# Two f32 blocks on one core: the second block's attention goes by head pairs on array halves

## The chip, the cores and the metric

One core of a Trainium2 chip runs the whole program, in f32. TensorE multiplies, VectorE and ScalarE do what stands between the products, GpSimd and SyncE issue transfers. The metric is the device time of one execution in microseconds, the median of several.

## The reference

Two blocks run one after the other on 256 tokens of width 1024. The first has two layers with 16 experts each. The second, which the change concerns, has two layers of this form:

```
h = rmsnorm(x); proj = h @ w_in            # q, k, v: 24 heads of 64; then 3 gates of 1024
A, 12 heads: 3 groups (window, dilation) of 4 heads; softmax within a group,
             groups mixed by softmax over their log-sum-exp
B, 6 heads:  causal softmax over 256 keys
C, 6 heads:  stick breaking: a = exp(log sigmoid(z) + suffix sums of log sigmoid(-z))
merged = sum over A, B, C of sigmoid(gate) * (o @ w_out)
x = x + merged @ w_o;  x = x + relu(rmsnorm(x) @ w_up)**2 @ w_down
```

A head of A with its two partners of the other groups is one softmax over all their keys, divided once. The kernel computes it so: one row of scores over three heads, one maximum, one sum.

## The kernel before

The kernel is one program with a written stream of instructions per engine. In the second block a loop of two turns holds a layer. All banks of PSUM are given out in the order of a list of tickets (`_tickets`, line 230 on): eight banks in turn, and an engine that wants a bank waits until its last user has drained it. The weights come through a ring of six slots of 2 MB; each piece of 1024 columns is split by ScalarE into a high part and by VectorE into a low part, and TensorE makes three products (`split_piece`, line 1236).

The stage of the change lies between the projection (`qkv`) and the merge. It goes:

- Q and K are transposed on TensorE, 12 banks with four transposes each (`qkT`), and ScalarE copies all of them to SBUF.
- A and B make 20 units (`AB_UNITS`): a head index and a tile `t` of 128 queries. A unit has three kinds of work on TensorE: scores (`s`), transposes of P in blocks of 128x128 (`t`, three steps later), and the product of P transposed with V (`o`, five steps later). Its product holds P transposed as the weights and lets V's 64 columns stream.
- VectorE adds the mask and takes the maximum in one instruction (line 2312), scales it (2319), and at the end divides the unit's output by the sum (`weights_out`, lines 2052 and 2053). ScalarE takes the exponential with its sum (1731) and copies transposed blocks and outputs (1412).
- C makes 6 units (`stick_unit`): scores, `exp`, `ln`, softplus, suffix sums by products with a triangle of ones, `exp`, product with V. They stand between the others by `C_STEPS`.
- `b2_schedule` is the one order for all engines; lags differ slightly (`ATT_LAGS`, `ATT_LAGS_ACT`), and an engine takes its own kinds from it.
- The outputs lie with tokens in partitions (`b2_ocat`). TensorE transposes them (`ocat`, 16 transposes), ScalarE and VectorE split them from the banks, and the tokens kept for the gates and the first weight pieces are split behind the stage's last unit.
- Then the merge begins (`merge`, chunk 0, the first gate).

## Time and profile before

| | us |
|---|---|
| median of 3 runs (range) | 2422.63 (2421.67 to 2425.56) |
| the profiled execution | 2422.34 |
| its span | 2420.6 |
| TensorE busy | 2070.6 (86%) |
| VectorE busy | 994.1 (41%) |
| ScalarE busy | 760.4 (31%) |
| mean granted clock of TensorE | 0.939 of full |

The profiled execution's own time is its span and 1.7 us around it; sums are made against it. The page's slices of 60.5 us show TensorE at 9 or 8 tenths over most of the span and at 5 to 7 in the second expert layer, where the transfers stand at 9. The second block is the last 38% of the span, with transfers at 0 to 5 tenths. In the page's chain TensorE holds 62% and the ring's transfers 30%.

### The profile page before, as it was taken

What the parts mean: (1) busy time and instruction counts of PE and PEld (TensorE: products, weight loads), DVE (VectorE), ACT (ScalarE), POOL (GpSimd) and SP (SyncE); (2) the same over time, 40 slices, a digit from 0 to 9 for tenths busy, and PEclk for the clock granted to TensorE, in tenths of its full rate; (3) what the DMA queues carried; (4) which work ended last, traced back from release to release, by engine and by line L of the source; (5) the groups of instructions that cost most, each with busy time, mean ns of one, the idle gap of its engine ahead of it and who ended that gap; (6) DMA issues with size and microseconds to landing.
All of it is one profiled execution on the core that took longest, in us unless ns stands there. A gap on an engine that the chain in (4) does not pass through costs nothing.

```text
span 2420.6 us, 40801 instructions
## 1 busy us (share of the span) xinstructions
PE 2070.6 (86%) x16984; PEld 1581.7 (65%) x16984; DVE 994.1 (41%) x1971; ACT 760.4 (31%) x1361; POOL 7.2 (0%) x16
## 2 busy tenths in 40 slices
PE   5999898989897889756666657999999989998998
PEld 4777764545443667634443445887899878788997
DVE  3245531212221645401010105556666654756665
ACT  3235310000000535200000004565454444744444
POOL 0000000000000000000000000000000000000000
PEclk9999999999999989877787878999999989999999
DMA  9667159999999521599999997513544535055440
GB/s 400 252 270 326 36 226 428 428 427 427 427 428 428 239 90 50 215 427 426 426 426 427 425 427 303 184 61 142 207 174 178 200 145 193 17 179 212 174 174 18
DMA packets 45586, 643.96 MB, mean 266 GB/s; under 512 B 5168, under 2 KB 5440, under 8 KB 6496
## 3 DMA queue, kind: packets, MB, share of 16 engines
q1 hardware_dynamic: 44352, 637.14, 64.7%
q0 software_dynamic: 1056, 4.23, 0.4%
q8 instruction: 138, 2.26, 0.4%
q14 instruction: 40, 0.33, 0.0%
HBM read 640.30 MB, written 1.05 MB: 265 GB/s over the span
## 4 chain that ended last, share of the span: by engine, by line
PE 62%; DMA 30%; DVE 3%; ACT 2%; issue 2%; SPq 0%; DVEq 0%; ACTq 0%
PE bank L788 59%; DMA ring<-in_stream 30%; PE bank L796 3%; ACT arena L1412 1%; DVE tokens_low L1853 0%; ACT arena L1567 0%; DVE arena L2359 0%; DVE tokens_low L2251 0%; ACT weights_high L1412 0%; DVE weights_low L2251 0%; ACT arena L1444 0%; DVE x L1904 0%; DVE arena L2019 0%; ACT arena L1458 0%; ACT arena L1433 0%
## 5 line engine op out<-in xcount | busy, mean ns | idle before, releaser
L788 PE MATMUL bank<-ring,arena 128*32 128x128 f32 (+3 forms) x7736 | 628.7, 386 | 220.9 <-DMA ring<-in_stream 219.5
L788 PEld LDWEIGHTS bank<-ring,arena 128*32 128x32 f32 (+1 forms) x7736 | 368.7, 136 | 452.4 <-DMA ring<-in_stream 281.5
L2251 DVE TENSOR_TENSOR weights_low<-ring,weights_high 128x1024 fp32r<-128x1024 f32 (+2 forms) x288 | 343.3, 1195 | 292.5 <-ACT weights_high L1412 290.7
L1412 ACT ACTIVATE weights_high<-ring 128x1024 fp32r<-128x1024 f32 (+2 forms) x288 | 297.4, 1035 | 345.2 <-PE bank L788 343.4
L1412 ACT ACTIVATE arena<-bank 128x512 f32<-128x512 f32 (+6 forms) x303 | 129.7, 458 | 418.6 <-PE bank L796 299.7
L788 PE MATMUL bank<-arena 128*128 128x64 f32 (+6 forms) x1292 | 242.8, 337 | 12.0 <-DVE arena L2019 4.8
L788 PE MATMUL bank<-weights_high,tokens_high 128*128 128x512 f32 (+2 forms) x576 | 220.0, 382 | 7.0 <-DVE weights_low L2251 3.1
L788 PE MATMUL bank<-weights_low,tokens_high 128*128 128x512 f32 (+2 forms) x576 | 219.1, 380 | 0.0
L788 PE MATMUL bank<-weights_high,tokens_low 128*128 128x512 f32 (+2 forms) x576 | 218.9, 380 | 0.0
L2009 DVE TENSOR_TENSOR arena<-arena,bank 128x256 f32<-128x256 f32 (+1 forms) x64 | 22.7, 354 | 453.4 <-PE bank L788 453.4
L1537 ACT ACTIVATE arena<-bank 128x256 f32<-128x256 f32 (+1 forms) x64 | 21.1, 330 | 590.3 <-PE bank L788 590.3
L788 PEld LDWEIGHTS bank<-arena 128*128 128x128 f32 (+2 forms) x1292 | 170.0, 195 | 50.4 <-issue 34.6
L796 PE MATMUL bank<-base,arena 128*128 128x128 f32 (+2 forms) x880 | 149.1, 304 | 55.2 <-DVE arena L2248 19.7
L796 PEld LDWEIGHTS bank<-base,arena 128*128 128x128 f32 (+2 forms) x880 | 109.4, 153 | 128.7 <-issue 81.1
L2019 DVE TENSOR_TENSOR arena<-bank,arena 32x512 f32<-32x512 f32 (+1 forms) x128 | 70.9, 554 | 267.2 <-PE bank L788 265.9
L788 PE MATMUL bank<-tokens_high,weights_high 128*128 128x256 f32 x512 | 145.8, 285 | 0.0
L788 PE MATMUL bank<-tokens_high,weights_low 128*128 128x256 f32 x512 | 145.5, 284 | 0.0
L788 PE MATMUL bank<-tokens_low,weights_high 128*128 128x256 f32 x512 | 145.3, 284 | 0.0
L788 PEld LDWEIGHTS bank<-weights_high,tokens_high 128*128 128x128 f32 x576 | 109.5, 190 | 27.9 <-issue 5.2
L788 PE MATMUL bank<-weights_high,hidden_high 128*128 128x512 f32 x320 | 124.7, 390 | 0.0
L788 PE MATMUL bank<-weights_low,hidden_high 128*128 128x512 f32 x320 | 124.7, 390 | 0.0
L788 PE MATMUL bank<-weights_high,hidden_low 128*128 128x512 f32 x320 | 124.5, 389 | 0.0
(190 smaller groups left out, 2385.5 us busy)
## 6 DMA issues: line engine op xcount, KB each, us to landing
ring<-in_stream SPq DMA_DIRECT2D x302, 2048.0 KB, 23.2
x<-in_x_in SPq DMA_DIRECT2D x1, 2048.0 KB, 10.8
arena<-in_od_pack POOLq DMA_DIRECT2D x1, 1024.0 KB, 12.7
arena<-in_gains POOLq DMA_DIRECT2D x2, 512.0 KB, 5.9
out<-arena SPq DMA_DIRECT2D x1, 1024.0 KB, 4.0
arena<-in_b_masks POOLq DMA_DIRECT2D x1, 896.0 KB, 11.4
arena<-in_ev_pack POOLq DMA_DIRECT2D x1, 582.0 KB, 10.7
arena<-in_ev_pack POOLq DMA_DIRECT2D x1, 512.0 KB, 9.7
```

Source lines behind the costliest of these rows:

```text
L788: ins = pe.matmul(o, lhsT, rhs, start=start, stop=stop)
L796: ins = pe.transpose(o, in_, base[0:n, IDENT:IDENT + n])
L1412: ins = act.activation(o, i, ACT.Copy)
L1537: act.activation(moe_sil[:, c, 0:width], bank(moe, (g, e, f"a{c}"))[:, 0:width], ACT.Silu)\
L2009: dve.tensor_tensor(moe_g[:, c, 0:width], moe_sil[:, c, 0:width], bank(moe, (g, e, f"b{c}"))[:, 0:width], ALU.mult)\
L2019: ins = dve.tensor_tensor(moe_yst[rows_of, s, cols], bank(moe, (g, e, "y"))[at:at + CAP, 0:yw], bc[rows_of, s if streams == 2 else 1, cols ...
L2251: dve.tensor_tensor(dst, whole, high.bitcast(F32), ALU.subtract).then_inc(sig, 1)
```

## The change

A unit becomes a pair of heads that share a 128-row tile of Q and K transposed: one head in partitions 0 to 63, the other in 64 to 127. A has four units (a pair with one tile of queries), B three (a pair with both tiles of queries), C three pairs.

- Scores are issued in turn for the two heads, each head into its own bank.
- The exponentials have no division behind them at the output. VectorE divides P in SBUF by the sums (kind `n`) before TensorE transposes it. The transposes of each head wait for its `b2_weights`.
- The product holds V's 64 columns as the weights and streams P transposed, 128 columns; the two heads write to partitions 0 to 63 and 64 to 127 of one bank. What comes out is the output transposed, as the merge wants it. The transposes of `ocat` go; the split of the outputs is from SBUF (`split_outputs`), two pieces of 1024 columns.
- The copies of outputs are all ScalarE's. Half of the copies of Q and K go to VectorE.
- Lags are 2 for `t` and 3 for `o`, and VectorE's `n` is 1 behind `s`.
- The splits of tokens and of two weight pieces move into the end of the stage; tokens are split in the order 2, 3, 0, 1.
- Buffers lie elsewhere in the arena, and two new waits name several banks at once (`vacant_after`, `all_filled`).

Its core, first the order and TensorE's part (masks, tickets and buffers are left out):

```diff
+B2_ATT_LAGS = [("t", 2), ("s", 0), ("o", 3)]
+B2_ATT_LAGS_DVE = [("s", 0), ("n", 1), ("o", 3)]
+AB_UNITS = [("A", 0, 1), ("B", 0, None), ("A", 0, 0), ("B", 1, None), ("A", 1, 1), ("B", 2, None), ("A", 1, 0)]
+C_PAIRS = 3
...
-C_STEPS = [[("s", 2 * n), ("s", 2 * n + 1)] for n in range(3)] + [[("l", u) for u in C_UNITS], [("p", u) for u in C_UNITS] + [("c", 0)]]
-C_STEPS += [[("c", u + 1), ("o", u)] for u in range(5)] + [[("o", 5)]]
+C_STEPS = [[("s", j)] for j in range(C_PAIRS)] + [[("l", j) for j in range(C_PAIRS)], [("p", j) for j in range(C_PAIRS)] + [("c", 0)]]
+C_STEPS += [[("c", 1), ("o", 0)], [("c", 2), ("o", 1)], [("o", 2)]]
...
+            yield "ab", name, u
+        if i >= 1 and c_steps:
+            for name, j in c_steps.pop(0):
                 if name in c_kinds:
-                    for n in range(TT if name == "o" else 1):
-                        yield "c", name, u, n
+                    yield "c", name, j
...
+ATT_PIECES = 2
+TOKEN_ORDER = (2, 3, 0, 1)
...
+                def softmax_pair(kind, u):
                     unit = AB_UNITS[u]
-                    t = unit[2]
-                    per_bank = ab_keys_per_bank(*unit)
-                    b.vacant("ab", key)
-                    o = bank("ab", key)
+                    blocks = ab_blocks(unit)
+                    keys = b2_tickets("ab", kind, u)
                     if kind == "s":
...
-                            mm(o[:, at[0] * P:(at[-1] + 1) * P], b2_qt[r:r + 64, hd // 2, t * P:(t + 1) * P],
-                               b2_kt[r:r + 64, hd // 2, kts[0] * P:(kts[-1] + 1) * P], True, True,
-                               fills("ab", key) if q == len(heads) - 1 else None)
+                        b.vacant_after([("ab", key) for key in keys], columns_of(x[0] for x in blocks))
+                        for n, (first, end) in enumerate(ab_banks(unit)):
+                            at = first
+                            while at < end:
+                                pair, t, kt = blocks[at]
+                                kts = sum(x[0:2] == (pair, t) for x in blocks[at:end])
+                                for e in range(2):
+                                    key = (kind, u, e, n)
+                                    r = slice(64 * e, 64 * e + 64)
+                                    mm(bank("ab", key)[:, (at - first) * P:(at - first + kts) * P], b2_qt[r, pair, t * P:(t + 1) * P],
+                                       b2_kt[r, pair, kt * P:(kt + kts) * P], True, True, fills("ab", key) if at + kts == end else None)
+                                at += kts
                     elif kind == "t":
-                        if n == 0:
-                            pe.wait_ge(sem("b2_p"), i * len(AB_UNITS) + u + 1)
-                        for m in range(len(per_bank[n])):
-                            turn(o[:, m * P:(m + 1) * P], b2_s[:, u % S_BUFS, (4 * n + m) * P:(4 * n + m + 1) * P],
-                                 sig=fills("ab", key) if m == len(per_bank[n]) - 1 else None)
+                        for _, _, e, n in keys:
+                            key = (kind, u, e, n)
+                            first, end = ab_banks(unit)[n]
+                            if n == 0:
+                                pe.wait_ge(sem("b2_weights"), i * (2 * len(AB_UNITS)) + 2 * u + e + 1)
+                            b.vacant("ab", key)
+                            for m in range(first, end):
+                                turn(bank("ab", key)[:, (m - first) * P:(m - first + 1) * P], b2_s(unit)[:, e, m * P:(m + 1) * P],
+                                     sig=fills("ab", key) if m == end - 1 else None)
...
-                        for m, (hd, kt) in enumerate(keys):
-                            mm(o[:, 0:64], b2_pt[:, u % 2, m, :], b2_v[:, kt, hd * 64:(hd + 1) * 64], m == 0, m == len(keys) - 1,
-                               fills("ab", key) if m == len(keys) - 1 else None)
...
+                        done = [("ab", x) for x in b2_tickets("ab", "t", u)] + [("qkv", (8, 1))] * (u == 0)
+                        b.vacant_after([("ab", key) for key in keys], done)
+                        for r, (first, end) in enumerate(ab_rows(unit)):
+                            key = (kind, u, r)
+                            for m in range(first, end):
+                                pair, _, kt = blocks[m]
+                                for e in range(2):
+                                    hd = 2 * pair + e
+                                    mm(bank("ab", key)[64 * e:64 * e + 64, 0:P], b2_v[:, kt, hd * 64:(hd + 1) * 64], b2_pt(unit)[:, e, m, :],
+                                       m == first, m == end - 1, fills("ab", key) if m == end - 1 and e == 1 else None)
...
-                for which, kind, u, n in b2_schedule(ATT_LAGS):
-                    (softmax_unit if which == "ab" else stick_unit)(kind, u, n)
...
+                for which, kind, u in b2_schedule(B2_ATT_LAGS):
+                    (softmax_pair if which == "ab" else stick_pair)(kind, u)
```

ScalarE's outputs and token splits, then VectorE's division of P, its end of the stage and the split of the outputs:

```diff
+                    else:
+                        kind_at, j, t = unit
+                        for r, key in enumerate(b2_tickets("ab", kind, u)):
+                            b.filled("ab", key)
+                            tile, cols = (j, t) if kind_at == "A" else (2 + j, r)
+                            copy(b2_ocat[:, tile, cols * P:(cols + 1) * P], bank("ab", key)[:, 0:P], frees("ab", key))
+                        if u == len(AB_UNITS) - 3:
+
+                            b.filled("ab", b2_tickets("ab", "s", len(AB_UNITS) - 1)[-1])
+                            b.filled("c", ("s", C_PAIRS - 1, 1))
+                            act.wait_ge(sem("b2_tokens"), i * 4 + 4)
+                            for pair in TOKEN_ORDER[0:2]:
+                                split_tokens(pair)
...
+                    elif kind == "n":
+                        dve.wait_ge(sem("b2_p"), i * sum(AB_EVENTS) + AB_AT[u] + AB_EVENTS[u])
+                        steps.do(dve.reciprocal(rl[:, cols], l[:, cols]))
+                        for e in range(2):
+                            for (first, end), col in zip(ab_rows(unit), ab_columns(u, e)):
+                                p = s[:, e, first * P:end * P]
+                                ins = dve.tensor_scalar(p, p, rl[:, col:col + 1], None, ALU.mult)
+                            ins.then_inc(sem("b2_weights"), 1)
...
+                for which, kind, u in b2_schedule(B2_ATT_LAGS_DVE, "spc"):
+                    (softmax_pair if which == "ab" else stick_pair)(kind, u)
+
+                b.filled("ab", b2_tickets("ab", "t", len(AB_UNITS) - 2)[-1])
+                for pair in TOKEN_ORDER[0:2]:
+                    split_tokens(pair)
+                split_weights("merge", 0, 0)
+                b.filled("c", ("o", C_PAIRS - 1, 1))
+                for pair in TOKEN_ORDER[2:4]:
+                    split_tokens(pair)
+                b.filled("ab", b2_tickets("ab", "t", len(AB_UNITS) - 1)[-1])
+                split_weights("merge", 0, 1)
+
+                def split_outputs():
+                    for n in range(2):
+                        dve.wait_ge(sem("ocat_hi"), i * 2 + n + 1)
+                        half = slice(4 * n, 4 * n + 4)
+                        low_part(o_lo[:, half, :], b2_ocat[:, half, :], o_hi[:, half, :], sem("ocat_lo"))
+
```

The order of instructions at three places. In the rows, `drained`, `filled` are the semaphores of banks, `b2_p` is ScalarE's exponential, `b2_weights` VectorE's division, `c_weights` and `c_softplus` belong to the stick-breaking heads; `arena` is SBUF, `base` the identity.

TensorE, about the first transposes and outputs, before:

```order
L1294 REGISTER_ALU [waits drained2]
L796 MATMUL bank<-base,arena 128x128 [waits b2_p]
L796 MATMUL bank<-base,arena 128x128 x2
L788 MATMUL bank<-arena 128x64 [waits drained2,drained3]
L788 MATMUL bank<-arena 128x64 x2
L788 MATMUL bank<-arena 128x128 [waits drained4]
L788 MATMUL bank<-arena 128x128 x2
L1294 REGISTER_ALU [waits drained5]
L796 MATMUL bank<-base,arena 128x128 [waits b2_p]
```

TensorE, about the second unit's transposes, after:

```order
L1352 REGISTER_ALU
L852 MATMUL bank<-base,arena 128x128 [waits drained4,b2_weights]
L852 MATMUL bank<-base,arena 128x128 x3
L852 MATMUL bank<-base,arena 128x128 [waits drained5]
L852 MATMUL bank<-base,arena 128x128
L844 MATMUL bank<-arena 128x128 [waits drained5,drained4,drained0,drained7,drained6]
L844 MATMUL bank<-arena 128x128 x5
L602 REGISTER_ALU
L844 MATMUL bank<-arena 128x256 [waits drained3,drained1,drained0]
L844 MATMUL bank<-arena 128x256
L844 MATMUL bank<-arena 128x128 x2
L1352 REGISTER_ALU
```

Three transposes with their unit's three products now stand as six or four per head, each head with a wait for VectorE; the scores of a later unit and of a C pair follow behind that wait.

VectorE, at the end of a unit's maxima, before:

```order
L2310 MEMSET statistics 128x1 [waits filled1]
L2312 ISA arena,statistics<-bank,arena 128x256
L2312 ISA statistics 128x1
L2318 TENSOR_REDUCE statistics<-statistics 128x1 [waits drained1]
L597 REGISTER_ALU
L2319 TENSOR_SCALAR statistics<-statistics 128x1 [waits dve_step]
L2052 RECIPROCAL statistics<-statistics 128x1 [waits filled3]
L597 REGISTER_ALU
L2053 TENSOR_SCALAR arena<-bank,statistics 128x64 [waits dve_step]
```

VectorE, at the first division of P, after:

```order
L2417 RECIPROCAL statistics<-statistics 128x2 [waits b2_p]
L641 REGISTER_ALU
L2421 TENSOR_SCALAR arena<-arena,statistics 128x768 [waits dve_step]
L2421 TENSOR_SCALAR arena<-arena,statistics 128x768
L594 REGISTER_ALU
L2429 SCALAR_TENSOR_TENSOR arena<-bank,arena 128x384 [waits filled0]
L2429 SCALAR_TENSOR_TENSOR arena<-bank,arena 128x384 [waits filled1]
L2433 SCALAR_TENSOR_TENSOR arena<-arena 128x2x384 [waits drained1,drained0]
L2404 MEMSET statistics 128x1 [waits filled6]
L2405 ISA arena,statistics<-bank,arena 128x384
L2405 ISA statistics 128x1
L2404 MEMSET statistics 128x1 [waits filled7]
```

The reciprocal stood ahead of a scaling of 64 columns from a bank and now stands ahead of two of 768 columns in SBUF; the C pair and the next unit's maxima are queued behind.

ScalarE, at the end of the stage, before:

```order
L1412 ACTIVATE arena<-bank 128x256 [waits filled1,filled0]
L1412 ACTIVATE arena<-bank 128x64 [waits filled2]
L1412 ACTIVATE arena<-bank 128x64 [waits filled3]
L1767 REGISTER_ALU [waits filled1,filled6]
L1412 ACTIVATE tokens_high<-x 128x512 [waits b2_tokens]
L1412 ACTIVATE tokens_high<-x 128x512 x3
L1694 REGISTER_ALU [waits slot_loaded5,filled6]
L1412 ACTIVATE weights_high<-ring 128x1024 [waits piece_used]
L1694 REGISTER_ALU
L1412 ACTIVATE weights_high<-ring 128x1024 [waits piece_used]
L1412 ACTIVATE weights_high<-ring 128x1024 [waits filled5]
L1412 ACTIVATE hidden_high<-bank 128x512 [waits filled6]
```

ScalarE, at the end of the stage, after:

```order
L611 REGISTER_ALU [waits drained7]
L1827 ACTIVATE arena<-arena 128x2x384 [waits drained0]
L1469 ACTIVATE arena<-bank 128x128 [waits filled1]
L1469 ACTIVATE arena<-bank 128x128 [waits filled2]
L1469 ACTIVATE arena<-bank 128x384 [waits filled3,filled5]
L1469 ACTIVATE arena<-bank 128x384 [waits filled4]
L1751 REGISTER_ALU [waits slot_loaded5]
L1469 ACTIVATE weights_high<-ring 128x1024 [waits piece_used]
L1469 ACTIVATE arena<-bank 128x128 [waits filled5]
L1469 ACTIVATE arena<-bank 128x128 [waits filled6]
L1469 ACTIVATE arena<-bank 128x128 [waits filled7]
L594 REGISTER_ALU
```

The token splits and the first weight piece stood behind all copies; now they stand between them, behind the last C exponential.

## Rows read from the trace of the kernel before

**Rows 1.** Timeline, TensorE: start us, us, instruction and count [idle before <-releaser].
```profile
1580.52 5.40 PE L796 MATMUL bank<-base,arena 128*128 128x128 f32 x48
...
1587.29 0.90 PE L788 MATMUL bank<-arena 64*128 64x128 f32 x6 [1.37 <-ACT arena L1412]
...
1638.10 0.50 PE L788 MATMUL bank<-weights_high,tokens_high 128*128 128x512 f32 x1 [1.55 <-DVE weights_low L2251]
```

**Rows 2.** Stretches: the stage in both layers; busy us (instructions), clock, DMA.
```profile
1585.90:1638.10 52.20, 47.61 (x348) 41.06 (x347) 37.67 (x166) 40.17 (x107) 0.00 (x0) 1.00 0.04 16
2057.90:2110.10 52.20, 47.62 (x347) 41.05 (x346) 37.67 (x166) 40.18 (x107) 0.00 (x0) 1.00 0.04 16
```

**Rows 3.** Groups by form, TensorE, 1586 to 1638.1: busy us, mean ns | idle before.
```profile
L788 PE MATMUL bank<-arena 128*128 128x64 f32 x144 | 18.6, 267 | 0.0
L796 PE MATMUL bank<-base,arena 128*128 128x128 f32 x70 | 12.1, 287 | 0.6 <-issue 0.6
L788 PE MATMUL bank<-arena 64*128 64x256 f32 x48 | 12.0, 400 | 0.0
L788 PE MATMUL bank<-arena 64*128 64x128 f32 x48 | 7.9, 292 | 1.4 <-ACT arena L1412 1.4
L788 PE MATMUL bank<-arena,base 128*128 128x256 f32 x12 | 3.9, 411 | 1.0 <-DVE arena L2336 1.0
L788 PE MATMUL bank<-arena,base 128*128 128x128 f32 x24 | 3.6, 274 | 0.0
```

**Rows 4.** TensorE: one group by form (1590.05 to 1591.45), then timeline rows.
```profile
L788 PE MATMUL bank<-arena 64*128 64x256 f32 x6 | 1.5, 376 | 0.0
...
1593.62 0.93 PE L788 MATMUL bank<-arena 64*128 64x256 f32 x8
...
402.38 3.67 PE L788 MATMUL bank<-ring,arena 128*64 128x256 f32 x32 [1.24 <-DMA ring<-in_stream]
...
1591.96 0.93 PE L788 MATMUL bank<-arena 64*128 64x128 f32 x6
1592.82 0.88 PE L796 MATMUL bank<-base,arena 128*128 128x128 f32 x6
```

**Rows 5.** VectorE: timeline rows, then one group by form of the whole trace.
```profile
1589.10 0.69 DVE L2312 CUSTOM_DVE_ANT_0 arena<-bank,arena 128x512 f32<-128x512 f32 x1
...
1589.72 0.42 DVE L2312 CUSTOM_DVE_ANT_0 arena<-bank,arena 128x256 f32<-128x256 f32 x1
...
1590.45 0.55 DVE L2312 CUSTOM_DVE_ANT_0 arena<-bank,arena 128x384 f32<-128x384 f32 x1
...
1591.12 0.55 DVE L2329 SCALAR_TENSOR_TENSOR arena<-bank,arena 128x384 f32<-128x384 f32 x1
...
1592.18 0.55 DVE L2329 SCALAR_TENSOR_TENSOR arena<-bank,arena 128x384 f32<-128x384 f32 x1
...
L2248 DVE TENSOR_SCALAR arena<-x,statistics 128x1024 f32<-128x1024 f32 x8 | 6.0, 754 | 0.3
```

**Rows 6.** ScalarE: timeline rows.
```profile
1590.56 0.94 ACT L1731 ACTIVATE arena<-arena,statistics 128x768 f32<-128x768 f32 x1 [0.83 <-DVE statistics L2319]
...
1591.49 0.60 ACT L1731 ACTIVATE arena<-arena,statistics 128x384 f32<-128x384 f32 x1
...
1595.64 0.85 ACT L1412 ACTIVATE arena<-bank 128x512 f32<-128x512 f32 x2
...
1608.24 2.59 ACT L1749 ACTIVATE arena<-arena 128x384 f32<-128x384 f32 x6
...
1633.49 2.19 ACT L1412 ACTIVATE tokens_high<-x 128x512 fp32r<-128x512 f32 x4
```

**Rows 7.** Stretches at the layer's second norm, and TensorE's timeline there.
```profile
1752.00:1755.40 3.40, 1.06 (x9) 0.85 (x8) 3.18 (x5) 2.75 (x4) 0.00 (x0) 1.00 0.68 289
1755.40:1762.20 6.80, 5.26 (x24) 5.12 (x25) 4.74 (x12) 4.82 (x14) 0.00 (x0) 0.50 0.56 181
...
1756.94 3.67 PE L796 MATMUL bank<-base,arena 128*128 128x128 f32 x16 [3.88 <-DVE arena L2248]
```

311 lines of the change are left out of this document (171 added, 140 removed).

## The prediction

> **What bounds the kernel now.** The change touches one stage of the second block, once in each of its two layers: from the last transpose of Q and K to the first product of the merge with the weights. I read the timeline of TensorE first, for the borders: the 48 transposes begin at 1580.52 and are over at 1585.9, the first score starts at 1587.29 after a wait of 1.37 us for a copy, and the first merge product starts at 1638.10, 1.55 us after the engine fell idle [rows 1]. The stage is thus 52.2 us. The table of stretches puts both layers beside each other: TensorE busy 47.6 us of 52.2 in either, VectorE 37.7, ScalarE 40.2, granted clock 1.00, DMA share 0.04 [rows 2]. So TensorE ends the waits here, the stream of weights doesn't, and 52.2 us are spent twice. The other two engines have 15 and 12 us to spare per layer, and that is the ceiling of any gain: below about 40 us they would hold the stage.
>
> **What TensorE does in it.** By form there are 144 instructions for 64 columns, 70 transposes, 48 scores of 256 and 48 of 128 columns, 12 and 24 for the suffix sums [rows 3]. Each matmul of plain f32 stands twice in the records (72 output products are written, 144 are recorded). A slot is the start-to-start time in a run: the 48 transposes took 5.40 us, 0.11 each [rows 1]; six scores of 256 columns took 1.5 us, 0.22 each [rows 4]. I take 0.11 for up to 128 columns too, and for 64: the form with 64 columns is no shorter than a transpose with 128, so half of its columns buy nothing. By these slots: outputs 144 x 0.11 = 15.8, transposes 7.7, scores 48 x 0.22 + 48 x 0.11 = 15.8, suffix sums 2.6 + 2.6; 44.5 together.
>
> **What the change does to that.** (a) The two heads of a pair stand in rows 0 to 63 and 64 to 127, and their scores now follow each other. Where this happens already, in the stick-breaking scores, eight instructions (four of 256, four of 128 columns) took 0.93 us [rows 4]; alone they would be 4 x 0.22 + 4 x 0.11 = 1.3 us and the tail of the last, some 1.45 in all. The other scores of before keep to one half within a unit. So scores go from 15.8 (less some 2 for those that are paired already) to 7.9. (b) Values are the weights now (64 columns of the array), P transposed is what streams (128 columns), and the heads of a pair go to the two column halves of one bank. The expert products of the first block have that form: 32 instructions of 256 columns on 64 columns of the array in 3.67 us, 0.11 each and not 0.22 [rows 4]. 144 instructions at half of 0.11 are 7.9 us instead of 15.8. (c) Outputs come out transposed, so the 16 transposes of ocat go: 1.8 us. (d) 54 transposes (5.9) and the suffix sums (5.2) stay. Sum after: 7.9 + 7.9 + 5.9 + 5.2 = 26.9 us.
>
> One cost speaks against it. Where TensorE goes from transposes to scores on half the rows and back, six scores that need 0.67 us last 0.86, from 1591.96 to 1592.82 [rows 4]; I take 0.17 for each change of shape. After has some 24 of them per layer: 4.1 us. The Trainium skill says in TensorEngine Tiling (Array Packing), Key Properties, that a change of tiling mode drains the engine; the row agrees in direction, with 0.19 us where the two orders meet. TensorE is then 31 us of work in the stage, 21 below what it is given now. It can't be the bound at the full clock.
>
> **What is late next.** Zero is the end of the turns. Scores start at 0 and not at 1.4, since half of the Q and K copies are VectorE's now, and the first unit needs only early ones. Costs of VectorE: a 512-column maximum 0.62 to the next start, a 256-column one 0.37, then reduction and scaling; from 1589.10 to 1590.45 that is one head [rows 5]. The forms 0.69, 0.55, 0.42 lie on a line, which gives 0.29 for 128 columns. Two heads: A with 6 blocks 2.45, A with 3 blocks 1.25, B 1.4. A stick-breaking pair is 2.0, from 1591.12 to 1592.18 twice, a little less [rows 5]. New is the scaling of P in SBUF, in place of 20 scalings of outputs: a scaling of 1024 columns takes 0.75 [rows 5], so I estimate 0.55 for 768, 0.32 for 384, 0.25 and 0.17 for 256 and 128, with a reciprocal ahead: 1.3, 0.85 and 1.0 per unit. Bounds: were it at the rate of the maximum (0.69 for 512) it would cost 4 us more in a layer; at nothing, 6 us less. ScalarE: 0.93 for an exponential of 768 with its sum, 0.60 for 384 [rows 6], 0.50 and 0.39 on that line; copies 0.48 and 0.28 for 512 and 256 columns (0.85 for the two with their end), on that line 0.17 for the small ones; 0.75 for a stick-breaking pair, since six heads took 2.59 [rows 6].
>
> The first unit goes round all engines before anything can overlap: scores of its first banks 1.1, maxima to 3.6, exponentials to 5.5, scaling to 6.9. From there VectorE's order holds it, for its work is the longest: 2.0, 1.25, 1.0, 2.0, 1.4, 0.85, 2.0, 2.45, 1.0, 1.4, 1.3, 2.8 (three softplus), 1.0, 1.25, 1.0, 1.0, 0.85 are 24.6 us, to 31.5, and in three places it stands waiting for scores that TensorE issues only behind the transposes, which wait for VectorE's own scaling (1.1, 1.1, 0.4): 34.1. ScalarE lies beside this with 30 us. Then comes the tail. The last suffix sums end at 36.1 on TensorE, VectorE subtracts to 37.2, and ScalarE holds everything behind the last stick-breaking exponential: 0.75, two output copies 0.34, transposes' copies 0.78, a weight piece 1.0 (twice the columns of a token split), four output copies 0.68, and the third token split 0.53 (2.19 for four, [rows 6]), to 41.3. The merge's first piece asks for that third split, since tokens are split in the order 2, 3, 0, 1, and VectorE's half of it adds 0.6: the merge starts at 42. The weight piece's own low part is made before that and is not in the way.
>
> So 52.2 becomes 42 with the clock as it is. But TensorE now stands idle from 2.6 to 6.4, then 2.5 and 2.9 us in two later places, and some 2.2 before the merge; before, the longest was 1.55. After an idle stretch like the last one of the mixer, 1.06 us busy of 3.40 before 1755.4, the granted clock was 0.50 (1.2 GHz of 2.4) for the 6.8 us behind it, with 5.26 busy [rows 7]. If that comes three times and half of each lies beside VectorE's work, I price it 1.3, 1.0 and, where the merge starts on it, 1.7: 4.0 us. The stage is 46.0, 6.2 shorter. Twice that is 12.4 us. The profiled execution took 2422.34, 0.3 below the median of 2422.63; 2422.34 - 12.4 = 2409.9, so **2410**. Elsewhere nothing is added: split work that was done after the stage is done in it, and the merge stays TensorE's.
>
> **Rivals.** *The clock holds.* The stage before was never below 1.00 though half of its instructions use half the array or half the columns [rows 2, 3]. Against: none of its gaps came near 3.8 us. 2 x 10.2 saved: 2402.
>
> *TensorE stays at the lower clock.* This is the slow side. Transposes and short products could be too little to bring the clock back once it fell; the 16 transposes behind 1756.94 ran at 0.50, and it took products behind them to rise [rows 7]. TensorE's 31 us are then 62, the stage is its own again and 9.8 longer: 2422 + 20 = 2442. It decides from two thirds of the stage at 0.50, where 31 x 1.68 reaches 52.2. The Trainium skill, TensorE: Matmul & The Clock Gate, PE-mode transpose, says transposes don't count as busy in the same way; by that rule it would come out so. The trace speaks half against it: with 70 transposes in the stage the clock stood at 1.00 [rows 2, 3].
>
> *Hand-overs eat the gain.* Units are few and large (7 pairs for 20 heads) and the distance from score to transpose is 2 steps, not 3. If a step is not what VectorE has in it (about 4) but what a unit needs to go round maxima, exponentials, scaling, transposes and scores (2.45 + 1.9 + 1.3 + 1.3 + 1.3 = 8.2 for two steps, and more with ScalarE's queue), ten steps and the tail are 50 us and more: no change, 2420. For: after, TensorE's scores of unit u + 2 queue behind a wait for VectorE; against: small units between the large ones.
>
> *Column halves don't pair here*, though heads in one bank alternate by instruction. Then outputs keep 15.8 us, 4.5 of them in the tail where TensorE leads: stage 50.5, 2419.
>
> **How the numbers follow.** Forecast 0.47, the clock holds 0.21, lower clock throughout 0.12, hand-overs 0.13, no pairing 0.07. A measurement of this kernel tells some 0.2%, 4.8 us, from no change: below 2417.8 is faster. Forecast and held clock lie below, bar a tenth of the first; the two at 2419 and 2420 lie within. Faster 0.70, same 0.17, slower 0.13. The range for 8 in 10 goes from the clock that holds with scaling cheaper by 1 us a layer, 2400, to the two rivals of no change, 2421. The forecast's own is 2404 to 2416.
>
> **What would show it.** The stage in the table of stretches at 46 us and TensorE at some 30 to 35 busy with about 28 idle at the full clock; scores and outputs in runs of 0.11 per two instructions' columns; VectorE over 0.75 busy; idle time of TensorE put down to VectorE's scaling; a granted clock of 0.50 behind the first score group. Wrong: TensorE's outputs at 0.11 each, a stage over 50, or the first merge product waiting for anything but tokens or a weight piece.

## The result, and the profile after

The change makes the kernel faster, by a third of what was forecast: 2418.8 us against 2422.4 us in the runs made beside each other (12 of each), a ratio of 0.9982 with a 95% interval from 0.9975 to 0.9990. By the ratio that is 4.4 us (2.4 to 6.1), by the two medians alone 3.6, where 12.4 were forecast. The sign was right and 2418.8 lies in the wide range (2400 to 2421), but not in the forecast's own (2404 to 2416), and above the 2417.8 below which the prediction would have called it faster. The gain is a third of the forecast: the size was wrong.

The page's first part (busy us, share of the span, instructions), against 2070.6 for TensorE before:

```profile
PE 2044.4 (85%) x16952; PEld 1557.2 (64%) x16952; DVE 995.0 (41%) x1899; ACT 753.2 (31%) x1323; POOL 7.2 (0%) x16
```

TensorE lost 26 us of busy time, and the kernel 4. The stage of the change, in both layers, in the table of stretches (columns: window in us, its length; busy us and instructions of TensorE, its weight loads, VectorE, ScalarE, GpSimd; granted clock; DMA share; GB/s). The third row is a part of the first layer's stage, the next three are stretches in it and behind it:

```profile
1588.20:1637.10 48.90, 35.84 (x332) 29.54 (x331) 34.24 (x126) 36.23 (x92) 0.00 (x0) 0.90 0.04 16
2057.10:2106.80 49.70, 37.05 (x332) 30.43 (x331) 34.26 (x126) 36.24 (x92) 0.00 (x0) 0.86 0.04 17
1617.90:1635.20 17.30, 17.20 (x168) 14.85 (x168) 9.49 (x27) 13.98 (x39) 0.00 (x0) 0.91 0.00 1
1593.76:1600.59 6.83, 5.68 (x32) 4.89 (x32) 4.38 (x14) 4.32 (x15) 0.00 (x0) 0.50 0.00 0
1617.65:1621.07 3.42, 3.11 (x10) 2.75 (x11) 2.55 (x4) 3.39 (x10) 0.00 (x0) 0.50 0.00 0
1638.13:1641.55 3.42, 3.42 (x10) 2.68 (x9) 3.42 (x4) 2.48 (x3) 0.00 (x0) 0.50 0.02 5
```

Before, both layers had 52.2 us, TensorE 47.6 busy, clock 1.00 [rows 2]. Now the stage takes 48.8 and 49.6 us, TensorE is busy for 35.8 and 37.1 of them, and the clock is no longer whole. Two things stand out. TensorE waits 13 us in all, 11 of them ahead of 1617.9 and 1.9 at the merge. And in the 17.3 us from 1617.9 on it is busy for 17.20, without a gap; whether it binds there is tried below.

TensorE's timeline of the first layer (start us, us, instruction and count [idle before <-releaser]):

```profile
1582.82 5.40 PE L852 MATMUL bank<-base,arena 128*128 128x128 f32 x48
1588.15 2.87 PE L844 MATMUL bank<-arena 64*128 64x256 f32 x28
1594.87 2.82 PE L852 MATMUL bank<-base,arena 128*128 128x128 f32 x12 [3.84 <-DVE arena L2421]
1597.62 2.93 PE L844 MATMUL bank<-arena 64*128 64x128 f32 x20
...
1612.24 1.00 PE L852 MATMUL bank<-base,arena 128*128 128x128 f32 x6 [2.17 <-DVE arena L2421]
...
1617.96 3.52 PE L844 MATMUL bank<-arena,base 128*128 128x256 f32 x12 [3.06 <-DVE arena L2437]
1621.31 1.47 PE L852 MATMUL bank<-base,arena 128*128 128x128 f32 x12
...
1627.95 1.53 PE L844 MATMUL bank<-arena 128*64 128x128 f32 x24
...
1631.37 0.88 PE L844 MATMUL bank<-arena 128*64 128x128 f32 x12
...
1632.98 2.19 PE L844 MATMUL bank<-arena 128*64 128x128 f32 x36
1637.06 0.49 PE L844 MATMUL bank<-weights_high,tokens_high 128*128 128x512 f32 x1 [1.90 <-DVE tokens_low L2335]
```

Twelve transposes take 2.82 us at 0.50 (1594.87) and 1.47 at 1.00 (1621.31); the suffix sums of a pair take 3.52 at the lower clock, and 2.02 in the two later rows of them. The last row is the merge's first product, 48.84 us behind the last transpose of Q and K; it waits for tokens, as forecast.

VectorE's rows that follow an idle time, same columns:

```profile
1599.31 0.55 DVE L2405 CUSTOM_DVE_ANT_0 arena<-bank,arena 128x384 f32<-128x384 f32 x1 [1.98 <-issue]
...
1608.93 0.06 DVE L2404 MEMSET statistics<- 128x1 f32 x1 [0.85 <-PE bank L844]
...
1614.23 0.06 DVE L2404 MEMSET statistics<- 128x1 f32 x1 [1.59 <-PE bank L844]
...
1623.69 0.55 DVE L2405 CUSTOM_DVE_ANT_0 arena<-bank,arena 128x384 f32<-128x384 f32 x1 [1.62 <-issue]
...
1630.60 0.56 DVE L2443 TENSOR_TENSOR arena<-arena,bank 128x384 f32<-128x384 f32 x1 [2.62 <-PE bank L844]
```

The first four are waits for the scores of the third, fifth, sixth and seventh unit ("issue" stands where the view names no releaser; the unit's scores on TensorE, 1597.62 and 1622.72, lie just ahead). With 0.43 and 0.89 at the first suffix sums they make 7.36 us; the forecast had 2.6 for all of them. The last is VectorE waiting for the last suffix sums, which stand in TensorE's gapless stretch.

One thing in the profiled pair is not the change: the 48 transposes begin at 1582.82 and began at 1580.52 [rows 1]. Over all profiles of this study that start, ahead of which the kernels do the same work, lies anywhere from 1578.3 to 1584.8. The first block scatters by some us, so stages are compared from that row on.

### The profile page after: what moved, and what is told of

Read it like the earlier page. It is cut to its first block, busy times and chain, and to the rows that moved or that the text cites. A ratio compares the mean times of both kernels' runs of the same rounds, so it can differ in the third digit from the quotient of the medians.

```text
span 2417.0 us, 40559 instructions
## 1 busy us (share of the span) xinstructions
PE 2044.4 (85%) x16952; PEld 1557.2 (64%) x16952; DVE 995.0 (41%) x1899; ACT 753.2 (31%) x1323; POOL 7.2 (0%) x16
## 4 chain that ended last, share of the span: by engine, by line
PE 61%; DMA 30%; DVE 4%; issue 2%; ACT 2%; SPq 0%; DVEq 0%; ACTq 0%
PE bank L844 57%; DMA ring<-in_stream 30%; PE bank L852 4%; ACT arena L1469 0%; DVE tokens_low L1937 0%; ACT arena L1624 0%; DVE arena L2479 0%; ACT arena L1790 0%; ACT weights_high L1469 0%; DVE arena L2405 0%; DVE arena L2421 0%; DVE arena L2433 0%; ACT arena L1501 0%; DVE arena L2429 0%; DVE x L1988 0%
## 5 line engine op out<-in xcount | busy, mean ns | idle before, releaser
L1469 ACT ACTIVATE arena<-bank 128x512 f32<-128x512 f32 (+5 forms) x287 | 124.8, 460 | 415.4 <-PE bank L852 303.7
L844 PE MATMUL bank<-arena 128*128 128x128 f32 (+7 forms) x1292 | 213.0, 345 | 11.5 <-DVE arena L2103 4.8
L852 PE MATMUL bank<-base,arena 128*128 128x128 f32 (+2 forms) x848 | 143.5, 310 | 67.8 <-DVE arena L2332 20.0
L844 PEld LDWEIGHTS bank<-arena 128*128 128x128 f32 (+3 forms) x1292 | 142.2, 187 | 52.5 <-issue 41.2
## 6 DMA issues: line engine op xcount, KB each, us to landing
x<-in_x_in SPq DMA_DIRECT2D x1, 2048.0 KB, 10.2
```

The source lines that it names most:

```text
L844: ins = pe.matmul(o, lhsT, rhs, start=start, stop=stop)
L852: ins = pe.transpose(o, in_, base[0:n, IDENT:IDENT + n])
L1469: ins = act.activation(o, i, ACT.Copy)
```

## The experiments

Every kernel below was timed in five rounds or more beside the kernel before. "Stage" is from the end of the 48 transposes to the first product of the merge, in the first and in the second layer; the changed kernel's is 48.8 and 49.6. Three theories stood at the start: the order makes VectorE wait for scores that TensorE holds back (1), the clock falls (2), VectorE's work binds (3). Ratios are to the kernel before.

**Scores first.** TensorE issues a step's scores ahead of its transposes; ScalarE keeps its order.

```diff
-B2_ATT_LAGS = [("t", 2), ("s", 0), ("o", 3)]
+B2_ATT_LAGS = [("s", 0), ("t", 2), ("o", 3)]
+B2_ATT_LAGS_ACT = [("t", 2), ("s", 0), ("o", 3)]
```

> TensorE's order within a step is scores, transposes, outputs and not transposes, scores, outputs; ScalarE and VectorE keep their orders. Theory 1 (hand-over): the changed kernel lost its gain because the scores that VectorE needs next stand behind transposes that wait for VectorE's own division; VectorE's waits of 1.98, 0.85 and 1.62 us for scores go, the stage of 48.8 us falls to 45 or 46, and the time to about 2412. Theory 2 (clock): the waits are as long as they are because TensorE runs at 0.50 of its clock there; the order alone gives under 1 us a layer, 2417. Theory 3 (VectorE's work binds, as forecast): the waits go but its work fills the place, 1 to 2 us a layer, 2415.

Measured: 2410.1 us, ratio 0.9951 (0.9938 to 0.9965). Stage 45.4 and 46.2.

```profile
1584.60:1630.10 45.50, 35.71 (x332) 29.32 (x331) 34.39 (x126) 36.11 (x92) 0.00 (x0) 0.89 0.04 17
2050.20:2096.40 46.20, 36.02 (x331) 29.39 (x330) 34.15 (x126) 35.99 (x92) 0.00 (x0) 0.89 0.04 17
```

In the first layer work and clock are those of the changed kernel (in the second the clock is 0.89 for 0.86); 3.4 us are gone from the stage in each. VectorE's waits up to its last unit fall from 7.36 us to 3.7 in the first layer. Theory 1's number came (45 to 46).

**Products of constants in the waits.** TensorE multiplies constants into the bank that it fills next, so that it isn't idle there. The same call stands ahead of the wait for the softplus and of the merge's wait for tokens.

```diff
+FILL = {("t", 0): 4, ("t", 3): 2, ("c", 0): 3, ("merge", 0): 2}
...
+                def keep_busy(kind, u, o):
+                    for _ in range(FILL.get((kind, u), 0)):
+                        mm(o[:, 0:512], tri_ge, base[:, 0:512], True, True)
...
+                            b.vacant("ab", key)
+                            if (e, n) == (0, 0):
+                                keep_busy("t", u, bank("ab", key))
                             if n == 0:
                                 pe.wait_ge(sem("b2_weights"), i * (2 * len(AB_UNITS)) + 2 * u + e + 1)
-                            b.vacant("ab", key)
```

> TensorE makes products of constants, of 512 columns, into the bank that it fills next, in front of its four long waits (4 ahead of the first transposes, 3 ahead of the suffix sums, 2 ahead of the fourth unit's transposes, 2 ahead of the merge); all else is as in the changed kernel. Theory 2 (clock): granted clock 1.00 in the whole stage, the stage loses the 4.4 us that the pieces at 0.50 cost it and the merge the 1.7 behind it: 6 us a layer, 2407. Theory 1 (hand-over): the clock is mended, but VectorE's waits stay where they are, 2 us a layer, 2415. If the clock doesn't rise, or the products are too long and push the real ones back: 2419 or above.

Measured: 2410.2 us, ratio 0.9948 (0.9935 to 0.9962). Stage 45.7 in both. The stretch of the first layer:

```profile
1589.50:1635.30 45.80, 42.01 (x354) 29.96 (x353) 34.05 (x126) 35.96 (x92) 0.00 (x0) 1.00 0.04 18
```

TensorE's timeline at the first wait:

```profile
1592.27 3.70 PE L845 MATMUL bank<-base 128*128 128x512 f32 x8
1596.18 1.53 PE L853 MATMUL bank<-base,arena 128*128 128x128 f32 x12 [0.21 <-DVE arena L2430]
```

The clock is 1.00 throughout, and the stage loses 3.1 and 3.9 us. Behind it the changed kernel's merge ran at 0.50 for 3.42 us of the first layer (1638.13 above): its products start 0.43 us apart there and 0.23 apart otherwise, about 1.5 us in all. What the kernel gets back of that can't be told: from the merge's first product to the next layer's transposes 413.1 us pass here and 414.7 in the changed kernel, but over all profiles of the study this length is 412.7 to 415.4, in no order by the constants, and the kernel before, at 1.00 there, needed 414.4. Now VectorE's waits for scores, up to its last unit (waited for: us in total, times, longest us), of the changed kernel:

```profile
DVE arena L2405 <- issue: 3.6, 2, 2.0
DVE statistics L2404 <- PE bank L844: 2.9, 3, 1.6
```

and of this one:

```profile
DVE statistics L2413 <- PE bank L845: 2.9, 3, 1.6
DVE arena L2414 <- issue: 2.0, 1, 2.0
```

Of the two waits put down to "issue" (1.98 and 1.62 above) the first is gone, and so are the 0.43 and 0.89 at the first suffix sums: those were the clock's. The waits of 0.85 and 1.59 stand as they were, and the seventh unit's has grown from 1.62 to 1.99. So 4.4 us are left of 7.36, 2.9 less, nearly the 3.1 that the first layer's stage lost. The 2410 lies between the two theories' numbers (2407 and 2415), and both causes are there.

**Both.**

> Both edits together. If clock and hand-over are costs of their own, they add up: 4.5 and 3 us in the stage and 1.7 behind it, 2401 to 2403. If they are one cost (the waits are long since the clock is low, or the clock falls since the waits are long), the two give together what the larger gives alone, 2407 to 2411. If VectorE's work binds from then on, the stage ends near 42 us and the time near 2405.

Measured: 2406.6 us, ratio 0.9935 (0.9921 to 0.9949). Stage 44.2 in both.

```profile
1588.50:1632.70 44.20, 41.93 (x354) 30.14 (x353) 34.04 (x126) 35.81 (x92) 0.00 (x0) 1.00 0.04 18
```

Two groups of TensorE by form in that stretch (busy us, mean ns | idle before):

```profile
L846 PE MATMUL bank<-base 128*128 128x512 f32 x22 | 10.5, 611 | 0.0
L846 PE MATMUL bank<-arena 128*64 128x128 f32 x144 | 9.6, 278 | 0.0
```

Of TensorE's 41.9 us 10.5 are constants, so its own work at the full clock is about 31.4, where the forecast had 31. VectorE's waits up to its last unit, and its last scaling:

```profile
DVE statistics L2414 <- PE bank L854: 1.1, 1, 1.1
DVE arena L2453 <- PE bank L846: 1.3, 2, 1.0
DVE arena L2415 <- issue: 0.3, 1, 0.3
...
1622.73 0.75 DVE L2431 TENSOR_SCALAR arena<-arena,statistics 128x384 f32<-128x384 f32 x2
```

The waits are 2.8 us, and the last scaling ends 35.0 behind the transposes, where the forecast had 2.6 and 34.1. Alone the edits give 3.4 and 3.5 us a layer in the stage (means), together 5.1: they share 1.8, about the first wait, which stood behind transposes and was long because these ran at 0.50. What remains is 44.2, 2 above the 42 that the forecast had before it came to the clock. The chain of what ended last in this trace (start us, us, what) ends so:

```profile
1607.39 2.84 PE bank L846 x12
...
1613.75 0.96 DVE arena L2447
...
1614.76 2.89 PE bank L846 x24
...
1628.67 4.49 PE bank L846 x41
```

Up to 1614.76 it goes to and fro between VectorE (9.9 us) and TensorE (8.0). In TensorE's piece at 1607.39 stand the four constants ahead of the fourth unit's transposes, and VectorE waits 1.1 for those transposes: with scores first, these constants have come to lie on the path. From 1614.76 the chain is TensorE's alone. With the clock whole TensorE's stretch from the first suffix sums to the last output is full too:

```profile
1614.76:1630.70 15.94, 15.94 (x168) 13.62 (x168) 9.31 (x26) 14.02 (x39) 0.00 (x0) 1.00 0.00 1
```

**VectorE's division left out.** VectorE scales a single column of P for each row group, so the weights go into the products undivided.

```diff
-                                p = s[:, e, first * P:end * P]
+                                p = s[:, e, first * P:first * P + 1]
```

> VectorE scales one column of P for each row group and not all, so the division is left out of the computation; reciprocals, semaphores and orders stay. It takes some 5 us of VectorE's work out of each layer. Theory 3 (VectorE's work binds): 4 to 5 us a layer, 2409. Theory 1 (the circle of units binds in the first half, TensorE in the second): the first unit's two scalings (1.1 us) and about 0.5 in each of two or three later units, 2 to 2.5 us a layer, 2414. Were it nothing, VectorE's division would lie beside other work altogether.

> Both edits, and VectorE scales one column of P per row group, so the division is left out of the computation. Theory B (once clock and order are mended VectorE's work binds as forecast): the 5 us taken from it go from the stage up to the suffix sums, 3 to 4 us a layer, 2400. Theory A (the suffix sums start when ScalarE's and VectorE's softplus is done, and TensorE binds behind): what lies ahead of the softplus counts, 2 to 2.5 us a layer, less what the products of constants then hide, 2403.

The second expectation is for the same edit on top of the two above. Measured on the changed kernel: 2411.2 us, ratio 0.9958 (0.9945 to 0.9972), stage 47.2 and 46.0. On top of both edits: 2403.3 us, 0.9918 (0.9905 to 0.9931), stage 42.5.

```profile
1587.60:1634.80 47.20, 35.73 (x331) 29.88 (x330) 30.63 (x126) 36.00 (x92) 0.00 (x0) 0.89 0.04 17
2053.20:2099.20 46.00, 34.51 (x330) 28.74 (x330) 30.63 (x126) 35.96 (x92) 0.00 (x0) 0.93 0.04 16
```

The edit takes 3.6 us from VectorE (34.24 to 30.63), not 5. It gives 1.6 us in the first layer, where the clock is near that of the changed kernel (0.89 and 0.90), 3.6 in the second, where the clock is higher too (0.93 against 0.86), and 1.7 where it is whole (44.2 to 42.5). So less than half of this work is on the path. VectorE's work does not hold the whole stage.

**Outputs by head.** The loops over heads and key blocks change places in the output products; the stick-breaking pairs' are changed alike, which is not shown.

```diff
-                            for m in range(first, end):
-                                pair, _, kt = blocks[m]
-                                for e in range(2):
+                            for e in range(2):
+                                for m in range(first, end):
+                                    pair, _, kt = blocks[m]
```

> The changed kernel with the output products issued head by head and not in turn for the two heads, so that the two column halves of the array don't work beside each other. TensorE's work grows by up to 144 x 0.055 = 7.9 us a layer. Theory A (TensorE is on the path only from the suffix sums to the merge, where 17 us without a gap stood in the changed kernel's trace): outputs of units 4 to 7 and of the stick-breaking pairs lie there, 96 of the 144, so the stage grows by 5 us, 2429. Theory B (VectorE's work holds the stage, TensorE has room): under 1 us a layer, 2420. Column halves that don't pair in the changed kernel at all: no change and no longer rows.

Measured: 2417.6 us, 0.9978 (0.9967 to 0.9988), stage 48.7 and 48.8. It settles little, because the edit took away only a part of what it was to take away: the 144 outputs are busy for 12.2 us against 9.6. Timeline:

```profile
1627.72 2.46 PE L844 MATMUL bank<-arena 128*64 128x128 f32 x24
...
1632.06 0.93 PE L844 MATMUL bank<-arena 128*64 128x128 f32 x12
...
1633.72 2.46 PE L844 MATMUL bank<-arena 128*64 128x128 f32 x36
```

By the loops the twelve instructions of a stick-breaking pair now come in runs of two and four of one head, and take 0.93 us against 0.88 in turn. The last 36 come in runs of two to six and take 2.46 against 2.19. The 24 of the unit with six key blocks come in two runs of twelve, and they take 2.46 against 1.53 in turn. So the halves still work beside each other across runs of up to six, and for the most part not across runs of twelve. The Trainium skill says in TensorEngine Tiling (Array Packing), Key Properties, that different tiles can run matmuls in parallel; the rows agree for heads in turn and in short runs, and only in part for runs of twelve.

**Both heads on one column half**, so that nothing can overlap (on top of the loops above). The second head's outputs go to columns that are not copied, so half of the attention outputs are missing from the computation.

```diff
-                                    mm(bank("ab", key)[64 * e:64 * e + 64, 0:P], b2_v[:, kt, hd * 64:(hd + 1) * 64], b2_pt(unit)[:, e, m, :],
+                                    mm(bank("ab", key)[0:64, e * P:e * P + P], b2_v[:, kt, hd * 64:(hd + 1) * 64], b2_pt(unit)[:, e, m, :],
```

> The changed kernel with both heads' output products on the same 64 columns of the array, one head after the other; the second head's output goes to other columns of the bank and isn't copied, so half of the attention outputs are missing from the computation. Unlike in the run with the heads one after the other, nothing can overlap: TensorE's outputs take 144 x 0.11 = 15.8 us and not 7.9. Theory A (TensorE alone holds the 17 us from the suffix sums to the last output): five eighths of the growth, 5 us, are in the stage, 2427 to 2429. Theory B (VectorE holds it): 1 us a layer, 2420. The clock may give back up to 2 us a layer, since TensorE is busy for longer.

Measured: 2423.2 us, ratio 1.0001 (0.9992 to 1.0010), stage 52.7 and 51.5.

The outputs by form, in the first layer's stage:

```profile
L844 PE MATMUL bank<-arena 128*64 128x128 f32 x144 | 17.4, 275 | 0.0
```

The stretch from the first suffix sums to the last output, and the end of it on TensorE's timeline:

```profile
1615.10:1637.50 22.40, 22.36 (x168) 20.02 (x168) 11.01 (x27) 15.75 (x43) 0.00 (x0) 0.93 0.00 1
```

```profile
1626.40 2.83 PE L844 MATMUL bank<-arena 128*64 128x128 f32 x24
...
1631.11 1.52 PE L844 MATMUL bank<-arena 128*64 128x128 f32 x12
...
1633.37 4.14 PE L844 MATMUL bank<-arena 128*64 128x128 f32 x36
1637.96 0.49 PE L844 MATMUL bank<-weights_high,tokens_high 128*128 128x512 f32 x1 [0.45 <-DVE tokens_low L2335]
```

The 144 outputs now take 17.4 us, with both halves 9.6 (before, with 64 columns streaming, 18.6 [rows 3]). The stretch from the first suffix sums to the last output grows from 17.3 to 22.4 us, the 5 that theory A gave, and stays without a gap; 96 of the 144 outputs lie in it, two thirds and not the five eighths of the expectation. So TensorE binds there. At the end 1.5 come back, since the merge's wait for the token split is 0.45 and not 1.90; the first layer's stage is 3.9 longer. In the second layer the clock was at 0.50 for 6.8 us and not for 13.7, and only 1.9 are left. With one column half in use, the change makes no difference that can be measured: without the pairing nothing of its gain is left.

**Stick-breaking heads a step earlier**, with both edits; then the same with fewer constants. In both ScalarE also splits the second weight piece earlier, right behind the first and ahead of the last outputs' copies, so two things change at once (that edit is not shown).

```diff
-C_STEPS = [[("s", j)] for j in range(C_PAIRS)] + [[("l", j) for j in range(C_PAIRS)], [("p", j) for j in range(C_PAIRS)] + [("c", 0)]]
+C_STEPS = [[("s", 0)], [("s", 1)], [("s", 2)] + [("l", j) for j in range(C_PAIRS)], [("p", j) for j in range(C_PAIRS)] + [("c", 0)]]
```

> Both edits of the run before (scores first, products of constants in the waits), and the softplus, suffix sums and outputs of the stick-breaking heads one step earlier; the second weight piece is then split behind the first. Theory A (TensorE binds from the suffix sums on, and waits 12 to 13 us ahead of them): the gapless stretch begins 2 to 4 us sooner relative to the units and the stage of 44.2 us loses 2 to 3, 2402. Theory B (VectorE's order binds): the same instructions in another order, 2407.

> Scores first, the stick-breaking heads a step earlier, no products of constants ahead of the fourth unit's transposes (where TensorE no longer waited) and only one ahead of the merge. In the earlier run of this order these cost 2 and 1 us and a copy 1.4. Theory A (TensorE binds from the suffix sums on, so an earlier start of them shortens the stage): 45.9 less 3, 43, 2403. If what is late is ScalarE's queue at the end (token splits ahead of the last unit's copies), the gain is 1 to 2 us a layer, 2407.

Measured: 2412.0 us (0.9946, 0.9933 to 0.9959) and 2410.1 us (0.9945, 0.9932 to 0.9959), stages 45.9 and 44.8. Both miss. In both the suffix sums begin 22.3 us behind the transposes and not 26.3, but what follows is 4.5 us longer in the second kernel (22.4 for 17.9), since more of the units now stands behind their start, and TensorE waits once more at the end (its row on the timeline):

```profile
1629.28 0.88 PE L846 MATMUL bank<-arena 128*64 128x128 f32 x12 [1.37 <-ACT arena L1479]
```

The last unit's outputs wait for ScalarE's copy of its transposes, which has token splits ahead of it. So an earlier start of the suffix sums gained nothing here. How much of that is the last unit coming as late, and how much the split moved ahead, isn't shown.

**The small A unit first**, with both edits; then with fewer constants.

```diff
-AB_UNITS = [("A", 0, 1), ("B", 0, None), ("A", 0, 0), ("B", 1, None), ("A", 1, 1), ("B", 2, None), ("A", 1, 0)]
+AB_UNITS = [("A", 0, 0), ("B", 0, None), ("A", 0, 1), ("B", 1, None), ("A", 1, 1), ("B", 2, None), ("A", 1, 0)]
```

> Both edits (scores first, products of constants), and the first A unit is that of the first 128 queries (3 blocks per head), not that of the second (6 blocks). The first round through VectorE and ScalarE took 6.7 us in the changed kernel; with maxima and exponentials of 384 columns it takes about 3 us less, and the large unit goes round later beside others. If the first round is on the path: 2 to 3 us a layer, 2402. If TensorE's and VectorE's work behind it binds anyway: 2407. The four products of constants would then be too long by 2 us and hide part of it.

> Scores first, the small A unit first, and fewer products of constants (1 ahead of the first transposes, 1 ahead of the fourth unit's, 2 ahead of the suffix sums, 2 ahead of the merge). In the run with the small unit and four such products they ended 3 us behind VectorE's first scaling. If the first round is on the path to the suffix sums: 2 us a layer from 44.3 to 42.3, 2402, if the clock holds with fewer of them; if VectorE's order holds what lies between, 0 to 1 us, 2406; with the clock falling again, 2410.

Measured: 2406.8 us (0.9931, 0.9918 to 0.9944), stage 44.4, and 2404.6 us (0.9926, 0.9912 to 0.9939), stage 43.4.

```profile
1590.20:1633.60 43.40, 37.85 (x342) 28.28 (x342) 34.03 (x126) 35.97 (x92) 0.00 (x0) 1.00 0.04 18
```

The first transposes start 4.9 us behind the scores and not 6.7, and the clock holds with 12 recorded instructions of constants instead of 22; yet the stage gains 0.7, not 2. A shorter first round is worth little; why the rest doesn't follow wasn't isolated. This is the fastest kernel of the study that computes everything: 17.9 us (14.8 to 21.3) below the kernel before.

**All Q and K copies on ScalarE again.**

> The changed kernel with all copies of Q and K transposed on ScalarE, as in the kernel before. By the forecast the scores then start up to 1.4 us later and the first maxima with them, and ScalarE's table load behind the copies may end later: 1.0 to 1.4 us a layer slower, 2421. If the copies lie beside the transposes anyway: no change, 2418.

Measured: 2417.4 us, 0.9975 (0.9965 to 0.9986): no difference from the changed kernel. Scores start 0.17 us behind the last transpose:

```profile
1584.98 2.87 PE L844 MATMUL bank<-arena 64*128 64x256 f32 x28 [0.17 <-issue]
```

Both stages:

```profile
1584.80:1635.70 50.90, 38.09 (x331) 31.66 (x330) 33.45 (x125) 37.34 (x94) 0.00 (x0) 0.83 0.04 15
2054.00:2103.80 49.80, 36.62 (x332) 30.22 (x331) 33.40 (x125) 37.38 (x94) 0.00 (x0) 0.90 0.04 16
```

So it isn't the shared copies that took away the 1.37 us of before; by the diff it is that a unit waits for the banks of its own columns of Q and K alone, which is argued and wasn't tried. In the first stage, 2.1 us longer than the changed kernel's, the clock was at 0.50 for 17.1 us.

## Why the prediction was wrong in size

**What bounded before, and TensorE's slots: right.** 31 us of work were forecast, 31.4 measured with the clock whole. Column halves pair (9.6 us for 144, 17.4 on one half) and the transposes of ocat are gone. Changes of shape weren't measured by themselves; the sum comes out with 0.17 for each. The rival "column halves don't pair" is out. The run on one half shows its case: 2419 and a stage of 50.5 forecast, 2423 and 52.7 and 51.5 measured.

**"It can't be the bound at the full clock": wrong as a step.** The sum over the stage was right, the conclusion wasn't. TensorE does 17.2 of its 35.8 us without a gap in the last third, and with the clock whole 15.94 of 15.94. By the order that is because suffix sums, transposes and outputs of four steps all come behind the softplus and VectorE's first units. A mean of 31 in 42 hid a stretch that is full. The run on one column half shows that it binds: the added work of 96 outputs lengthens just that stretch by 5.1.

**The first round: right.** Scores start at once, though not for the reason that stood first: with all copies on ScalarE they still come 0.17 us behind the transposes. Scaling was to be done at 6.9; both heads' was at 7.2, and the first head's transposes began at 6.7.

**VectorE's order, 34.1 us: the term that failed.** Its last scaling ends at 1627.97, 39.8 behind the transposes. Its work behind the first scaling was near (25.3 for 24.6), its waits were 7.36 and not 2.6. I counted three places where scores stand behind transposes that wait for VectorE, and put 1.1, 1.1 and 0.4 on them. Measured, VectorE waits for four units' scores, 1.98, 1.59, 1.62 and 0.85, and 1.32 at the first suffix sums. The clock held alone takes 2.9 of the 7.36 away, the order alone 3.7, and 3.5 and 3.4 us a layer come back in the stage; with both edits the waits are 2.8 and VectorE's order ends at 35.0, so it was the waits that were wrong, and not the work. This is the mechanism of the rival "hand-overs eat the gain" (scores of unit u + 2 behind a wait for VectorE), which had 0.13 of the chance: worth 3.4 us a layer, where its 2420 has 5 a layer more than the forecast.

**The clock: right in kind, low in price.** TensorE's long waits came as forecast (3.8, 2.5, 2.9 and 2.2 forecast, 3.84, 2.17, 3.06 and 1.90 measured), and so did the lower level, three times in the first layer (rows above). I put 4.0 us a layer on it, 2.3 in the stage and 1.7 behind it. Holding the clock returned 3.1 and 3.9 in the stage. Behind it the first layer's merge lost about 1.5 at its start, of which nothing can be told in the length up to the next transposes (414.7 for 414.4 before); in the second the merge began at 1.00 and the fall lay in the stage instead. In the kernels without constants the stage had between 6.8 and 17.1 us of it, and in four of the six not the same in both layers. "TensorE stays at the lower clock" is out: with transposes and short products alone it came back to 1.00, from 1600.6 to 1617.6 and again from 1621.1. By the Trainium skill's rule that transposes don't count as busy in the same way (TensorE: Matmul & The Clock Gate, PE-mode transpose) that rival would have come true; the trace disagrees, with 1.00 for these stretches, and it decides.

**The tail: right.** From the last suffix sums to the merge 5.9 us were forecast and 5.7 measured, and the merge waits for the third token split.

The sum, in the first layer: forecast 46.0, of which 1.7 behind the stage, so 44.3 in it. Measured 48.8, 4.5 more. VectorE's waits are 4.8 over, its work and the wait for the last suffix sums 2.1 over, the start and the tail even out, and the 2.3 of clock which I had added on top were already inside the waits. In two layers, from transposes to the end, the changed kernel saves 3.1 and 2.7 us; the profiled execution loses 2.3 again ahead of the second block, by scatter.

**Its other figures.** The chances of the outcome don't add up from those of the mechanisms: forecast (bar a tenth) and held clock give 0.63 for "faster", not 0.70, and what is left for "same" is 0.25, not 0.17. "About 28 idle" for TensorE fits no layer: 46 less 31 is 15, and 13 were measured. VectorE's share was 0.70 and not over 0.75. None of the three signs of being wrong came (outputs pair, the stage is under 50, the merge waits for tokens), and yet the size was wrong: they tested TensorE's part and the tail, and not VectorE's waits.

**What stays open.** With order and clock mended the stage is 43.4 to 44.2 us, with VectorE 34 and TensorE 31 of them. Neither an earlier start of the suffix sums nor a shorter first round shortened it by more than 0.7. In the trace with both edits the chain goes to and fro between VectorE and TensorE for 26.3 us and is TensorE's from there, 15.9 us and the constants in the merge's wait. Which steps of the first 26.3 us could be shortened wasn't isolated. Nor was the pairing of scores by rows undone by itself.

## What to carry to other kernels

A fixed order across engines is priced step by step: when an engine is asked for work in front of which it must wait for the asker's own later work, the wait is that whole round, whatever the sums of busy time say. Look at the fullest third of a stage, not its mean, before ruling an engine out as the bound. Ask also what lost work does to the clock: here TensorE's waits grew to 3.84 us and the clock fell, and some products of constants in its known waits, in the bank that it writes next, gave as much as the better order did, 3.5 us a layer.

## What the runs showed of the hardware

Products on the two column halves overlap even when they don't alternate, as long as the runs are short. Twelve instructions in runs of two and four took 0.93 us, alternating 0.88, on one half 1.52. In two runs of twelve, 24 took 2.46 us, alternating 1.53, on one half 2.83. How long the stage stood at the lower clock changed with small things: two executions of the same stage 469 us apart had 10.2 and 13.7 us at 0.50, and moving only copies between two engines made it 17.1 and 10.2, with no difference in the median (2417.4 us against 2418.8).
